# A one-step decoder layer on eight cores: fewer pages beside the queries, a split softmax, spaced rounds

## The edit

The pages are taken in another distribution: 20 of them (44 to 63) in stage 1, two a tile beside tiles 1 to 10, in buffers of their own (`ct0`, a ring of four in space of keys and values not yet in use); 14 in stage 2; and 94 in stage 3, of which those up to page 63 in three of four steps from step 3, the rest from five steps later. The index arithmetic moves to the start of stage 1. x tiles 3 and 4 are loaded only when the last two weight halves have landed. In stage 2 `weights(b)` is issued ahead of the pages of its place, and the memory weights at b = 6 and 9 behind it. The scores' softmax is done in two halves of four heads, the first beside heads 5 and 6, the second beside the memory matmuls; importance goes to steps 1 and 3 of the attention, the copy of the pooled sums likewise into it. The convolution is done in three pieces, one behind each column group. `sample(k)` gets larger distances, from step 137 on. The two convolution outputs become one output of 128 partitions, `conv_o`, stored by one transfer and put in order on the host. In stage 4 the order takes six tiles in each column block first, the 4 decoding rows come last, all six x tiles are loaded ahead of `gf`, the wait for `gf` stands in the first norm, the third output weight is loaded behind fourteen gathers, and the rounds stand three groups apart with their three parts behind a group each. The diff, cut:

```diff
-    conv_p = dout("conv_p", [2, 512]); memkv = dout("memkv", [256, 1024])
-    kv_s = dout("kv_s", [4, 1024]); win_s = dout("win_s", [512, 512]); conv_s = dout("conv_s", [2, 512])
+    conv_o = dout("conv_o", [128, 2, 4, 2]); memkv = dout("memkv", [256, 1024])
+    kv_s = dout("kv_s", [4, 1024]); win_s = dout("win_s", [512, 512])
...
+    ct0 = [part(kt_flat, 12288, 14336, F32), part(kt_flat, 14336, 16384, F32), part(vt_flat, 12480, 14528, F32), part(vt_flat, 14560, 16608, F32)]
+    idxf = part(kbcs, 1024, 1536, F32)
...
+    NP0, NP1 = 20, 34
+
+    def id_of(m):
+        return 44 + m if m < NP0 else m - NP0 if m < 64 else m
+
+    def ct_of(m):
+        return ct0[m % NR] if m < NP0 else ct[m % NR]
+
+    def prod_of(m):
+        return KT[:, 10 + m % 2].rearrange("p h t -> p (h t)") if m < NP0 else prod[m % 2][:]
...
+    def do_prod(m):
+        dve.wait_ge(*g.at("page%d" % (m % NR), m))
+        if m >= 2:
+            dve.wait_ge(*g.at("pg_mm", m - 2))
+        if m == NP0:
+            dve.wait_ge(*g.at("pool_mm"))
+        dve.tensor_tensor(out=prod_of(m).rearrange("p (a g d) -> p a g d", a=2, g=2), in0=ct_of(m).rearrange("p (a g d) -> p a g d", a=2, g=2),
+                          in1=arep[:].unsqueeze(2).to_broadcast([128, 2, 2, 128]), op=ALU.mult).then_inc(*g.up("prod", m))
+
+    def pages_mm(m):
+        pe.wait_ge(*g.at("prod", m))
+        for a in range(4):
+            c0 = (id_of(m) % 64 * 4 + a) * 2
+            t = pe.matmul(ps[7][:, c0:c0 + 2], lhsT=prod_of(m)[:, a * 128:(a + 1) * 128], rhs=ind2[:, :], start=True, stop=True)
+        t.then_inc(*g.up("pg_mm", m))
...
+        for t, src in ((ptrep, ptrepd), (rowc[:], rowd), (lasti[:], lastd)):
+            sp.dma_start(out=t, in_=src).then_inc(*g.up("const1e", by=16))
         for t, src in ((ropk, ropek), (arep[:], arepd), (wc[:], wcd)):
             sp.dma_start(out=t, in_=src).then_inc(*g.up("const1", by=16))
-        for t, src in ((ptrep, ptrepd), (rowc[:], rowd), (lasti[:], lastd)):
-            sp.dma_start(out=t, in_=src).then_inc(*g.up("const1e", by=16))
         for i in range(2, len(rows)):
             if i >= 3:
                 sp.wait_ge(*g.at("nrm_h", i - 3))
+            if i in (3, 4):
+                sp.wait_ge(*g.at("wkv2%d" % (i - 3)))
...
+        pool.wait_ge(*g.at("idxA"))
+        for m in range(NP0):
+            page(m)
...
+            for m in pages_of(i):
+                do_prod(m)
...
+    def pages_of(i):
+        return range(2 * (i - 1), min(2 * i, NP0)) if 1 <= i <= 10 else []
...
-        m = 0
+        m = NP0
         for b in range(4, len(blocks1) + 4):
-            while m < min(NP1, 4 + 9 * max(0, b - 5) // 2):
+            weights(b)
+            while m < min(NP1, NP0 + b - 2):
                 page(m)
                 m += 1
-            if b in (5, 7):
-                a = (b - 5) // 2
+            if b in (6, 9):
+                a = (b - 6) // 3
                 pool.dma_start(out=wmem[a], in_=wm_t[a]).then_inc(*g.up("wmem", a, 16))
-            weights(b)
...
+        def cs_exp(gg):
+            act.wait_ge(*g.at("cs_add", gg))
+            act.activation(out=Sc[:, :, 4 * gg:4 * gg + 4, :], in_=Sc[:, :, 4 * gg:4 * gg + 4, :], func=AF.Exp, scale=SCALE).then_inc(*g.up("cs_exp", gg))
...
+                if h == 5 and g3 == 2:
+                    cs_exp(0)
...
+            if h in (4, 7):
+                cs_add(h // 7)
+            if h == 6:
+                cs_norm(0)
         for i in range(3):
             gate(21 + i)
-        do_prod(63)
-        dve.wait_ge(*g.at("const2b"))
+        cs_norm(1)
...
+        return 6 * h + 2 + 3 * j
...
-    PG0, S0 = 3, 131
+    S0 = 137
+    page_it, it = {}, 2
+    for m in range(NP1, 128):
+        it += 5 if m == 64 else 2 if it % 4 == 2 else 1
+        page_it[m] = it
+    pages_at = {}
+    for m, it in page_it.items():
+        pages_at.setdefault(it, []).append(m)
+    assert page_it[127] + 3 < S0
...
-        with nc.allow_non_contiguous_dma(reason="tiny transposed conv-state store"):
-            for c in range(4):
-                sp.dma_start(out=conv_p[:, c * 128:(c + 1) * 128].rearrange("j p -> p j"), in_=cvo[:, 0, c, :]).then_inc(*g.up("small_out", by=16))
-                sp.dma_start(out=conv_s[:, c * 128:(c + 1) * 128].rearrange("j p -> p j"), in_=cvo[:, 1, c, :]).then_inc(*g.up("small_out", by=16))
+        sp.dma_start(out=conv_o, in_=cvo[:]).then_inc(*g.up("small_out", by=16))
...
+        pool.memset(selT, 0.0).then_inc(*g.up("selz"))
+        m = NP1
         for b in range(20, NB):
-            while m < min(128, 68 + 9 * (b - 19) // 2):
+            while m < 128 and page_it[m] <= 4 + FILL * (b - 19) // len(blocks2):
                 page(m)
                 m += 1
...
-                    y3 = yc.rearrange("p (s t) -> p s t", s=8)
-                    dve.tensor_scalar(y3, up_[:, :, 0:128], wcv[:, c, 0:1], None, op0=ALU.mult).then_inc(*g.up("cv"))
+            elif kind == "cb":
+                s0, s1 = c0 // 128, (c0 + no) // 128
+                y3 = yc.rearrange("p (s t) -> p s t", s=8)[:, s0:s1]
+                dve.wait_ge(*g.now("cv"))
+                dve.tensor_scalar(y3, up_[:, s0:s1, 0:128], wcv[:, c, 0:1], None, op0=ALU.mult).then_inc(*g.up("cv"))
+                if g3 == 2:
                     dve.tensor_scalar(ys[:], ups[:, 0:4], wcv[:, c, 0:1], None, op0=ALU.mult).then_inc(*g.up("cv"))
-                    for j in (1, 2):
-                        dve.wait_ge(*g.now("cv"))
-                        dve.scalar_tensor_tensor(out=y3, in0=up_[:, :, j:j + 128], scalar=wcv[:, c, j:j + 1], in1=y3, op0=ALU.mult, op1=ALU.add).then_inc(*g.up("cv"))
+                for j in (1, 2):
+                    dve.wait_ge(*g.now("cv"))
+                    dve.scalar_tensor_tensor(out=y3, in0=up_[:, s0:s1, j:j + 128], scalar=wcv[:, c, j:j + 1], in1=y3, op0=ALU.mult, op1=ALU.add).then_inc(*g.up("cv"))
+                    if g3 == 2:
                         dve.scalar_tensor_tensor(out=ys[:], in0=ups[:, j:j + 4], scalar=wcv[:, c, j:j + 1], in1=ys[:], op0=ALU.mult, op1=ALU.add).then_inc(*g.up("cv"))
...
+            if it in (1, 3):
+                importance(it // 2)
...
-            if k == 1:
+            if k == 2:
...
-            if k == 47:
+            if k == 55:
...
-    out_seq = [(c, s) for c in range(4) for s in range(4)] + [(c, s) for s in (4, 5, 8, 6, 7) for c in range(4)]
-    ring_of = {0: 0, 1: 1, 2: 2, 3: 3, 4: 4, 5: 5, 8: 2, 6: 0, 7: 1}
-    before_of = {8: 2, 6: 0, 7: 1}
-    norm_seq = [0, 1, 2, 3, 4, 5, 8, 6, 7]
+    out_seq = [(c, s) for c in range(4) for s in range(6)] + [(c, s) for s in (6, 7, 8) for c in range(4)]
+    ring_of = {0: 0, 1: 1, 2: 2, 3: 3, 4: 4, 5: 5, 6: 0, 7: 1, 8: 2}
+    before_of = {6: 0, 7: 1, 8: 2}
+    norm_seq = list(range(9))
     R0 = 2
+    rd = {R0 + 3 * r + j: (r, j) for r in range(8) for j in range(3)}
+    FIN = R0 + 24
...
-        for s in (0, 1, 2, 3):
+        for s in range(6):
             sp.dma_start(out=yb[ring_of[s]], in_=xall[s * 128:(s + 1) * 128, :]).then_inc(*g.up("xres%d" % s, s, 16))
         sp.dma_start(out=gfc, in_=gf).then_inc(*g.up("gf", by=16))
-        for s in (4, 5):
-            sp.dma_start(out=yb[ring_of[s]], in_=xall[s * 128:(s + 1) * 128, :]).then_inc(*g.up("xres%d" % s, s, 16))
...
-        for a in range(3):
+        for a in range(2):
...
+                pool.dma_start(out=wo[2], in_=wo_t[2]).then_inc(*g.up("wo2", by=16))
...
-        dve.wait_ge(*g.at("gf"))
...
+            if s == 0:
+                dve.wait_ge(*g.at("gf"))
...
-            if i >= R0:
-                r, odd = (i - R0) // 2, (i - R0) % 2
-                if r < 8:
-                    if odd == 0:
-                        kt_round(r)
-                        if r:
-                            pv_round(r - 1)
-                    else:
-                        s_round(r)
-            if i == R0 + 16:
-                pv_round(7)
+            if i in rd:
+                (kt_round, s_round, pv_round)[rd[i][1]](rd[i][0])
```

More of the change, by code:

```diff
@@ L402, in after @@
                 g.note("pool_mm", i, "k_tr")
+            for m in pages_of(i):
+                pages_mm(m)
         tiles_t(0)
@@ L954, in use6, with importance @@
             g.note({"pt": "pT", "cm": "on_c", "st": "selT", "ot": "mix", "mo": "memix"}[name], a, "b6_dve")
+        def importance(gg):
+            im = imp[:, 4 * gg:4 * gg + 4, :]
+            dve.wait_ge(*g.at("cs_n", gg))
+            dve.tensor_reduce(out=im, in_=Sc[:, 4:8, 4 * gg:4 * gg + 4, :].rearrange("p s h m -> p s m h"), axis=AX.X, op=ALU.add).then_inc(*g.up("cs"))
+            dve.wait_ge(*g.now("cs"))
+            dve.tensor_tensor(out=im, in0=im, in1=cmpc[:, 4:8, 1, :], op=ALU.mult).then_inc(*g.up("cs"))
+            dve.wait_ge(*g.now("cs"))
+            dve.tensor_tensor(out=im, in0=im, in1=cmpc[:, 4:8, 2, :], op=ALU.add).then_inc(*g.up("imp", gg))
         def top(i):
@@ L1727 @@
     win_ss[:, :, 508:, 0] = win_ss[:, :, 508:, 0][..., back]
```

(2 more changed lines are left out.)

259 lines of the change are left out of this document (122 added, 137 removed).

## The program it belongs to

```python
h = rms_norm(x, norm_g)
c_h, c_b, c_c, c_g, q, n_g, b_g, kv6, m_q, m_g = split_cols(h @ w_in)
y_a, conv_new = short_conv_mixer(c_h, c_b, c_c, conv_prev, w_conv)   # 3 taps over c_c * c_h, times c_b
y_a = silu(c_g) * y_a
k_cmp = compress(kv_all[:, :, 0], a_cmp[0], w_cmp[0])   # each block of 64 rows is pooled to one row,
v_cmp = compress(kv_all[:, :, 1], a_cmp[1], w_cmp[1])   # weighted by a_cmp, then times w_cmp
# softmax over the pooled keys gives o_cmp and an importance for each block of 64;
# o_sel attends over the 16 most important blocks, o_win over the last 512 rows
o_nsa = g0 * o_cmp + g1 * o_sel + g2 * o_win
y_b = silu(n_g) * o_nsa
y_m = silu(m_g) * gqa_attend(m_q, mem_k, mem_v)         # over 256 memory rows
y = rms_norm(x + concat(y_a, y_b, y_m) @ w_out, final_g)
```

## The kernel as it stood

| what | us |
|---|---|
| the three runs | 1121.99, 1121.56, 1108.53; median 1121.56 |
| the profiled execution | 1112.54 |
| its span, core 6 (all cores) | 1111.2 (1080.4 to 1111.2) |
| keys and values | 0 to 270 |
| queries, with scores of the pooled keys | 271 to 450 |
| memory matmuls, softmax, importance | 450 to 478 |
| attention, to the first output group | 478 to 904 |
| output projection | 904 to 1098 |
| last normalisation and store | 1098 to 1111 |

### Profiler output for the unedited kernel

The page is one execution under the profiler, slowest core; times in us unless marked ns, Lnnn a source line. Parts: engine busy times, 40 slices in busy tenths (PEclk is TensorE's granted clock), DMA queues, the critical chain, the costliest instruction groups (busy, mean ns, idle before and its releaser), DMA issues.

```text
span 1111.2 us, 20474 instructions; the slowest of 8 cores (1080.4 to 1111.2 us)
## 1 busy us (share of the span) xinstructions
PE 857.0 (77%) x6458; PEld 517.5 (47%) x6511; DVE 554.7 (50%) x1473; ACT 329.4 (30%) x607; POOL 222.7 (20%) x253
## 2 busy tenths in 40 slices
PE   1379999998867886667999888898966576763994
PEld 0135544554544554245667566665744332332442
DVE  2114544555446767567566677666544321112533
ACT  2113343442211211123455344443524420002311
POOL 2000000001334545112333232100003201543000
PEclk9679999998987999889999899988988688887997
DMA  9973342213987767334355454314114997557311
GB/s 206 216 154 115 104 169 86 106 77 62 183 152 178 182 169 162 85 114 106 87 126 135 102 121 110 66 24 76 21 1 75 161 187 232 71 70 167 142 40 78
DMA packets 39406, 131.07 MB, mean 118 GB/s; under 512 B 8786, under 2 KB 17306, under 8 KB 32938
## 3 DMA queue, kind: packets, MB, share of 16 engines
q0 software_dynamic: 28384, 82.84, 38.1%
q1 hardware_dynamic: 10918, 46.92, 12.6%
HBM read 164.78 MB, written 15.26 MB: 162 GB/s over the span
## 4 chain that ended last, share of the span: by engine, by line
PE 51%; DMA 15%; DVE 12%; issue 11%; another core or an unknown queue 3%; POOL 3%; ACT 3%; DVEq 1%; POOLq 0%; SPq 0%; ACTq 0%
PE ps L418 16%; PE ps L1259 10%; PE ps L1546 7%; DMA ostr<-cache,idxA 6%; DMA RW<-wkv_t 4%; PE ps L1206 4%; PE ps L1188 4%; PE ps L662 3%; DMA RW<-gf 2%; DVE prod L530 2%; POOL RW L1416 2%; ACT RW L862 2%; DMA ostr<-cache,RW 2%; PE ps L685 1%
## 5 line engine op out<-in xcount | busy, mean ns | idle before, releaser
L1259 PE MATMUL ps<-hTc,wt_all 128*128 128x384 bf16 (+2 forms) x1152 | 213.9, 322 | 1.0 <-DVE RW L1015 0.6
L862 ACT ACTIVATE RW<-ps 128x512 bf16<-128x512 f32 (+1 forms) x244 | 139.4, 576 | 236.5 <-PE ps L1188 183.9
L455 POOL DMA_INDIRECT ostr<-cache,idxA x128 | 128.1, 1001 | 253.9 <-DVE prod L530 217.1
L1259 PEld LDWEIGHTS ps<-hTc,wt_all 128*128 128x128 bf16 x1152 | 115.3, 101 | 50.0 <-issue 9.9
L418 PE MATMUL ps<-RW,hTc 128*128 128x512 bf16 (+1 forms) x421 | 103.8, 403 | 31.5 <-DMA RW<-wkv_t 20.1
L662 PE MATMUL ps<-hTc,wt_all 128*128 128x384 bf16 (+1 forms) x768 | 123.6, 320 | 0.0
L530 DVE TENSOR_TENSOR prod<-ostr,arep 128x512 bf16<-128x512 f32 x128 | 86.4, 683 | 49.7 <-DMA ostr<-cache,idxA 32.2
L1188 PE MATMUL ps<-QT,KT 128*128 128x256 bf16 x432 | 91.4, 291 | 23.4 <-ACT RW L862 21.6
L1206 PE MATMUL ps<-Vt,RW 128*128 128x129 bf16 x864 | 92.7, 232 | 12.8 <-DVE RW L900 9.4
L662 PEld LDWEIGHTS ps<-hTc,wt_all 128*128 128x128 bf16 x768 | 74.8, 100 | 37.8 <-issue 5.7
L450 POOL DMA_DIRECT2D wt_all<-win_t x40 | 23.7, 596 | 311.4 <-DVE QT L296 253.4
(11 more groups left out here) (334 smaller groups left out, 1052.9 us busy)
## 6 DMA issues: line engine op xcount, KB each, us to landing
wt_all<-win_t POOLq DMA_DIRECT2D x40, 512.0 KB
mixedT<-xall SPq DMA_DIRECT2D x12, 1024.0 KB, 6.0
RW<-wkv_t POOLq DMA_DIRECT2D x6, 1024.0 KB, 47.8
wt_all<-xall SPq DMA_DIRECT2D x4, 1024.0 KB
kv_own<-ostr SPq DMA_DIRECT2D x8, 512.0 KB, 3.4
RW<-wm_t POOLq DMA_DIRECT2D x2, 2048.0 KB, 19.0
hTc<-wo_t POOLq DMA_DIRECT2D x2, 2048.0 KB, 28.2
KT<-xall SPq DMA_DIRECT2D x4, 1024.0 KB, 11.5
```

The source lines that it names most:

```text
L455: pool.indirect_dma_start(out=ct[m % NR], out_offset=None, in_=cache2, in_offset=bass.IndirectOffsetOnAxis(ap=idxA[:, m:m + 1], axis=0)).t ...
L862: act.activation(out=PT[it % 3][:, 0:nt].rearrange("p j h q -> p (j h q)"), in_=ps[it % 2][:, 0:nt * 256], func=AF.Exp, scale=SCALE).then_ ...
L1259: t = pe.matmul(ps[4 + e % 2][:, 0:w], lhsT=wt[(16 + b) % 4][:, k, :], rhs=hTc[:, k, c0:c0 + w], start=k == 0, stop=k == 15)
```

## Measured

Faster: a run takes 8.9% less time than it did.

The changed kernel takes **1018.8 us** (median of four runs, 1014.6 to 1038.5). The kernel before took 1120.9 in its four. The ratio is **0.911, interval 0.905 to 0.917**: faster by 8.9%. The forecast was 995, with the range 958 to 1040. Some runs of this work are lengthened on one die at a lower granted clock (in the worst, cores 0 to 3 took 1078 to 1093 us at 0.80, the others 969 to 984 at 0.95 to 0.96); the ratios leave them out, so a median can stand above what its ratio says.

The account below looks back on a forecast made before the run. The bound was taken to change by stage: DMA, TensorE, then waits for pages, products, gathers and `gf`. Terms -1.4, -57, -9.5, -2, -47, -2.5 sum to -119 from 1112.5, 993, forecast as 995 us, range 958 to 1040.

Parts of the forecast that it names:

- Query stage and what follows: Query stage 122 us for 179, -57, and first attention step waiting 0.8 us instead of 10.31, -9.5.
- With two pages 14.54: Query stage: a head pair of blocks takes 14.30 us with one page when nothing waits, 14.54 with two.
- Rival (c): Query stage: weights become the wait, -35 instead of -57, total 1017 us; chance 0.07.
- 30 pages +13: Attention: 30 more pages cost between TensorE's 0.24 us each (7) and VectorE's 0.682 (20.5), taken as +13.
- the stores -13: End of attention: eight transposed stores become one, removing ScalarE's stall behind them; -13 us, bounds 0 and -15.6.
- the burst -6: Attention: the convolution's burst on VectorE, behind which TensorE ran dry, is cut in three; half taken, -6 us.
- Rival (b): Attention: pages cost VectorE's full price and latency, +30 instead of -2 and 10 us more, total 1035; chance 0.13.
- the rule on instruction fetches: Stall at the stores: fetches are mostly hidden, so the stall has another cause and stays; sum 13 us later.
- tile k is there at about 4(k+1) us: Output projection: x tiles land about 4 us apart, ahead of group k+4 at 3.53(k+4), so the adds are covered.
- rival (a): Output projection stays bound by its rounds as gathers queue; only 20 of 47 us come, total 1022; chance 0.13.
- Rival (d): Dense TensorE stages: a fuller TensorE gets a lower clock, adding 112 us, total 1107; chance 0.02.
- Rival (e): First stage: its twenty pages land late and hold up the next tile's normalisation; slower than before, 1135 us; chance 0.02.

Follow-up runs that it names:

- experiment 6: Changed kernel with x tiles 3 and 4 of the first stage loaded as soon as their buffers are free; first query block at 268.9 us instead of 265.8.
- Experiment 1: Changed kernel with every second page's sum in the query stage one column group later; query blocks 121.8 us, total 0.907 of the kernel before.
- experiment 3: Changed kernel with the convolution's two outputs stored in eight transfers of 4-byte elements again; steps 180 to 200 took mean 41.6 us instead of 33.3.

## Looking back

### Why the prediction was right, and where it was not

The measured 1018.8 lies in the range and 24 us above the forecast of 995. Of the terms the output projection held, one step of the query stage failed and made most of the miss, and the attention took longer than the sum gave it.

**Keys and values** (-1.4, measured -3.1). The last half came at 63.41 on core 6 instead of 69.76: 6.35 earlier, as the 6.2 of the sum. But only 3 to 5 of that hangs on the two x tiles (experiment 6); the rest, probably the smaller loads that were reordered, was not tried. The pages cost less than 0.24: from the start of tile 1 to the last matmul of tile 16 core 3 took 191.8 us instead of 188.5, so 0.17 each; two of them are a group of eight matmuls of 0.34 us.

**Query stage and what follows** (-66.5, measured -48.6): here a step failed. "With two pages 14.54" counted TensorE's own time and took VectorE's product for hidden, as VectorE was half idle. It is hidden in the sum of busy times, not in the order: the product stands behind the rotation, the sum ahead of the next pair. Experiment 1 shows that this place costs 11 of the 18 us, and with it gone the pair takes 14.35 and the stage the 122 that was forecast, in spite of a wait of 3.3 us behind the softmax half, which the sum had also called hidden. Some seven us stay: between the last query block and step 0 TensorE waits 2.04, 1.46, 0.78 and 2.65 us where the sum had one wait of 0.8. So the first attention step came at 424 us on average and not at 405 to 412. Rival (c), weights as the wait, did not come: not one wait on `wt_all`.

**Attention.** The terms that were tried: 30 pages +13, measured 12 (30 x 0.40); the stores -13, measured -8; the burst -6, measured -1 to -5. On quiet cores steps 0 to 200 went from 352.5 to 355.1 (experiment 1's profile, the attention unchanged), +2.6. Of the 0.40 a part is the page sum's place: a step later for the sum gives back 8.4 us over 94 pages, 0.09 each. What makes the rest of the price, VectorE's time for the product or its place among the other work, was not tried; in that kernel TensorE still waits for VectorE in the first hundred steps. Rival (b), VectorE's full 0.68 a page and waits for pages, is out with the 0.40. Importance, the spaced decode chain and the pages behind weights were not tried one by one; together they make what is left, 2.6 - 12 + 8 + (1 to 5), about 0 to 4, if the parts add up.

The prediction had put the waits without a local releaser down to the stores, which experiment 3 bears out. Its reading of the rule on instruction fetches was wrong: that a fetch is hidden does not make the stall stay, it leaves it to the stores. What it did not see is that there were two stalls: one at steps 193 to 198, from the stores, and one at steps 211 to 214 that the change does not touch. The second adds 15 us to steps 200 to 220 (37.4 against 22.0) on one group of cores. In the changed kernel's profile almost all of it comes back: step 200 to the last add takes 207.0 us on the stalled cores and 205.7 on the others. In the variants' profiles less does: where both groups can be compared, the stalled cores lose 1 to 10 us there. On quiet cores TensorE waits in the output projection for transfers that on stalled cores have landed meanwhile. Before the change it did cost 10 (256.8 against 246.6), which the old output order could not hide.

**Output projection** (-47, measured -45.3 with the end of the attention). The size held and two of its steps did: 3 groups a round cover the gathers (one wait of 3.8 us left), `gf` no longer stops anything. The step "tile k is there at about 4(k+1) us" failed: the x tiles took 25.8 us and more to land, since wo blocks, gathers and x tiles share the engines at 0.98. For that crowd the sum had allowed 8 us; TensorE of core 6 waited 13.9 in three places and 3.0 for ScalarE. Core 6 alone took 193.8 and 156.7 us from the first output group to the last add, 37 less and not 47; cores 0 to 3 took 144 to 147, the 147 of the sum, but probably because their stall had given the transfers time to land. That the size held is in part luck. The number of rival (a), 1022, is nearer to 1018.8 than mine, but not its mechanism: the rounds do not bind.

**The total.** The sum was made on core 6 and is 5 us off there, but by luck, with errors of both signs: keys and values -4.9 for -1.4, queries to step 0 -51.8 for -66.5, attention and output -57.7 for -49, the last because both stalls of that core went, and nothing shows the second to be the change's doing. Like against like it is less: the group of cores with the second stall went from 1107 us to 1012 (means of the profiles), the group without it from 1086 to 1003, 95 and 83 for the 119. In the profile after, another core is the slowest: the stretch from step 0 to 200 took 371.6 us on core 3 and 356.1 on core 6 in the same run, and step 200 to the last add 208.9 and 204.1. In every profile one group of cores has the stall at step 211, and in those of the changed kernel and its variants that group also takes 4 us and more longer in steps 0 to 100 on average. It was cores 4 to 7 in twelve of the fourteen profiles (in one of these cores 2 and 3 as well) and cores 0 to 3 in two. The group goes with the chip, as said above; why is open, and no experiment changed the transfers of that stretch as a whole. The tail's -2.5 was wrong: the 13.6 us are the chain of norm instructions and the store's latency, which 4 rows shorten by 0.2.

**Rival (d)** is out for the profiled run: 64 to 263 is 98% busy with a granted clock of 0.99, the 2.4 GHz level, and 873 to 933 has 1.00. Rival (e) is out: TensorE waits for no page product in the first stage.

### What to carry to other kernels

Work that fits into another engine's idle time is hidden only if its place in both orders fits too: look at what stands ahead of the producer and what stands behind the consumer, and put the consumer one piece of work later than the producer needs. When periodic side work is bound by latency, the period has to be longer than issue, landing and take-up together; the third group between rounds was worth 30 us, more than any order of transfers that was tried. And compare like cores: which cores have the second stall follows the chip, so core 6 before and core 6 after were not the same case, and the sum has to be made for a core with the stall and for one without.

### What was unexpected

Eight stores of 4-byte elements, together 0.01 MB, stopped the attention for 8 us on the average of all cores, and on core 0 the wait outlasted their last packet by 3.2 us. Moving a transfer of 4 MB from behind the gathers to ahead of them cost nothing; holding it back until it stood, with the fourth weight, right ahead of seven later gathers on POOL cost 17 to 22 us on the two cores that show it undisturbed.
